# Sparse branch of a hybrid attention layer: the high and the low half of the values in one stationary matrix, instead of one after the other

## The chip, the cores and the metric

The kernel runs on one core of a Trainium2 chip. The metric is device time in microseconds (us) for one execution of the whole layer; lower is better. TensorE is called PE in the rows, its weight loads PEld, VectorE DVE, ScalarE ACT, GpSimd POOL and SyncE SP.

## The reference, cut to what matters

One layer on 1024 tokens of width 1024 has three causal attention branches (a, b, c). Branch b is the sparse one: an indexer picks 256 keys for each query, and the eight query heads share one set of keys and values of width 64.

```python
def dsa_attention(q, k, v, q_idx, k_idx, w_idx, slopes):   # q: (B,S,8,64); k,v: (B,S,64), shared by the heads
    ...
        logits = jnp.einsum('bqhd,bqkd->bhqk', qb, ks, preferred_element_type=F32) * scale
        ...
        p = jax.nn.softmax(logits, axis=-1)
        return jnp.einsum('bhqk,bqkd->bqhd', p.astype(vs.dtype), vs)
```

All of it is float32. The kernel gets close to that precision by writing a number as a rounded high half plus the rest as a low half, both of type fp32r, and multiplying the halves.

## The kernel before

`build_plan` writes out one list of steps, and every engine walks through that list in order, doing its own part of each step and waiting on semaphores for the others. So the order of the work on each engine is fixed by the list.

The sparse branch runs in the phase named b. Its loop, `softmax_run`, goes through 64 units: 8 heads, and for each head 8 blocks of 128 queries. Block number b (0 to 7) has b + 1 chunks of 128 keys, so a head has 36 chunks and the phase 288. The loop is a pipeline. Turn s of it issues, in this order:

- the scores of unit s (PE, lines 857 and 858, into one of two PSUM slots), and on DVE the bias and the row maximum (line 1494);
- the exponential of unit s - 1 (ACT, line 1179, into the tile pb);
- a piece of "fill": one block of 12 matmuls of the merge of branch a (lines 727 to 729, tiles hs, yah and yal against the weights w_hl), so that PE has work in between; `pump(0.95)` gives a little under one piece for each turn;
- the product of probabilities and values of unit s - 3, the step "pv";
- the transposes of unit s - 2, the step "turn" (PE, line 898): up to four chunks go into one PSUM bank, so units of more than four chunks (b = 4 to 7, half of them) use two banks.

After the transposes, ACT copies each bank into the high half of the tile ptb (line 1189), and DVE writes the low half and frees the bank (line 1502).

The banks for "pv" and "turn" come from a ring of two, bank2 and bank3, which alternate. In one turn of the loop "pv" takes one of them, the first group of "turn" the other, and the second group, where there is one, the bank of "pv" again. `claim` makes PE wait until the bank's last reader has freed it.

In "pv", `split_product` (lines 725 to 729) makes three matmuls for each chunk of keys: high values with high probabilities, high values with low probabilities, low values with high probabilities. The values are the stationary matrix (128 keys by 64), the transposed probabilities the moving one (128 keys by 128 queries). The result, 64 by 128, is copied to the tile yb by ACT (line 1207), which frees the bank.

Of the kernel before, what the change touches and what calls it, by code (L numbers as in the profile page):

```python
# [21 lines left out]
P = 128  # L22
# [3 lines left out]
TB = T // P  # L26
HALF = 512
HD = 64
# [15 lines left out]
COL, at = {}, 0  # L44
# [287 lines left out]
def hybrid_layer_kernel(nc, x, norm_g, w_in, b_forget, g_cq, w_uq, w_uq_idx, g_ckv, w_ukv, w_a, w_b, w_c, w_o, final_g,  # L332
# [3 lines left out]
    with ExitStack() as ctx:  # L336
# [19 lines left out]
        with ExitStack() as es:  # L356
            vb_low = sb("vb_low", [P, TB, HD], F32R, es)
        c_tables = sb("c_tables", [P, 9 * HD])
        band, pairs = c_tables[:, 0:2 * P], c_tables[:, 2 * P:3 * P]
# [13 lines left out]
        def at(kib, name, shape, dt=F32):  # L373

            with ExitStack() as es:
# [12 lines left out]
        uq_raw, ix_raw = at(90, "uq_raw", [P, 2, B_HEADS, HD]), at(94, "ix_raw", [P, 2, IDX_HEADS, IDX_DIM])  # L388
        ukv_raw, ones = at(96, "ukv_raw", [P, 2, HD]), at(96.5, "ones", [P, P])
        iq_st, bq_st, relu_t = at(40, "iq_st", [P, 2, T], F32R), at(32, "bq_st", [P, T], F32R), at(86, "relu_t", [P, 2, T])  # L390

        v_st = at(48, "v_st", [P, 2, TB, HD], F32R)

# [5 lines left out]
             "a": [at(k, f"ka{k}", [P, 2, T], F32R) for k in (88, 56)]}  # L399
        V = {"c": [at(k, f"vc{k}", [P, TB, P]) for k in (32, 44)], "a": [at(k, f"va{k}", [P, TB, P]) for k in (68, 24)],  # L400
             "b": at(96, "vb", [P, TB, HD], F32R)}
        VT = {"c": at(48, "vtc", [P, T]), "a": at(72, "vta", [P, T])}
# [28 lines left out]
        kb_dram = nc.dram_tensor("kb_scratch", [P, 2, T], F32R, kind="Internal").ap()  # L431
        vb_dram = nc.dram_tensor("vb_scratch", [P, 2, TB, HD], F32R, kind="Internal").ap()
        m_dram = nc.dram_tensor("merged_scratch", [KC, P, T], F32, kind="Internal").ap()
# [18 lines left out]
        qk_high = sem("qk_high")  # L452
        v_high, p_high = sem("v_high"), sem("p_high")
        kv_spilled, q_spilled = sem("kv_spilled"), sem("q_spilled")
# [128 lines left out]
        @block.sync  # L583
        def _(sp):

            with nc.allow_non_contiguous_dma(reason="parameters, one value per partition"):
                sp.dma_start(gn[:], norm_g[0].rearrange("(k p) -> p k", p=P)).then_inc(consts_in, 16)
                sp.dma_start(gq[:, 0:2], g_cq[0].rearrange("(k p) -> p k", p=P)).then_inc(consts_in, 16)
                sp.dma_start(gq[:, 2:3], g_ckv[0].rearrange("(k p) -> p k", p=P)).then_inc(consts_in, 16)
                sp.dma_start(bf[:], b_forget[0].rearrange("(h o) -> h o", o=1)).then_inc(consts_in, 16)  # L590
            for i in range(TB):
                sp.dma_start(xn[:, i, :], x[0, i * P:(i + 1) * P, :]).then_inc(x_in[i], 16)
            sp.dma_start(uq_raw[:].rearrange("p k h d -> p k (h d)"),
                         w_uq[0].rearrange("(k p) n -> p k n", p=P)).then_inc(pw_in, 16)
            sp.dma_start(ix_raw[:].rearrange("p k h d -> p k (h d)"),
                         w_uq_idx[0].rearrange("(k p) n -> p k n", p=P)).then_inc(pw_in, 16)
            sp.dma_start(ukv_raw[:].rearrange("p a d -> p (a d)"), w_ukv[0]).then_inc(pw_in, 16)
# [12 lines left out]
            sp.wait_ge(stored, 16 * TB)  # L610

        @block.gpsimd
        def _(pool):
# [35 lines left out]
            for kind, a in plan:  # L649
                if kind == "phase":  # L650
# [15 lines left out]
                    if a["name"] == "b":  # L666
                        pool.dma_start(khb[:], kb_dram).then_inc(kv_in, 16)
                        pool.dma_start(V["b"][:], vb_dram[:, 0]).then_inc(kv_in, 16)
                        pool.dma_start(vb_low[:], vb_dram[:, 1]).then_inc(kv_in, 16)
                    if a["name"] == "b_merge":  # L670
# [53 lines left out]
        def _(pe):  # L724
# [7 lines left out]
            for kind, a in plan:  # L732
# [36 lines left out]
                elif kind == "rms_sum":  # L769
# [3 lines left out]
                    for th, u in enumerate(a["u"]):  # L773
                        claim(pe, u)
                        for c in range(a["n"]):
                            ins = pe.matmul(bank[u[0]][:], ones[:], c_tmp[:, c, th * HALF:(th + 1) * HALF],
                                            start=c == 0, stop=c == a["n"] - 1)
                        ins.then_inc(bank_full[u[0]], 1)
# [62 lines left out]
                elif kind == "logits":  # L841
# [5 lines left out]
                    if br == "b" and a["b"] == 0:  # L847
                        pe.wait_ge(kv_in, 48)
                        pe.wait_ge(qb_in[a["h"] % 2], 16 * (a["h"] // 2 + 1))
# [51 lines left out]
                elif kind == "pv":  # L901
# [9 lines left out]
                    if a["br"] == "b":  # L911
                        o = bank[a["pv"][0]][0:HD, 0:P]
                        for grp in a["groups"]:
                            pt = PT["b"][:, grp["tp"] % 2]
                            for j in range(grp["nc"]):
                                c = grp["c0"] + j
                                ins = split_product(o, V["b"][:, c, :], vb_low[:, c, :], pt[:, 0, j, :], pt[:, 1, j, :],
                                                    c == 0, c == n - 1)
                    else:
# [71 lines left out]
        def _(act):  # L991
# [26 lines left out]
            for kind, a in plan:  # L1018
# [78 lines left out]
                elif kind == "b_v":  # L1097
                    u = a["u"][0]
                    full(act, u)
                    A(v_st[:, 0].rearrange("p b d -> p (b d)"), bank[u[0]][:], ACTF.Copy).then_inc(v_high, 1)  # L1100
                elif kind in ("b_q", "i_q"):
# [92 lines left out]
                elif kind == "pv":  # L1194
# [3 lines left out]
                    if br == "b":  # L1198
                        y, src = Y[br][HD * a["hh"]:HD * a["hh"] + HD, ch, :], bank[a["pv"][0]][0:HD, 0:P]
                    else:  # L1200
# [74 lines left out]
        def _(dve):  # L1275
# [71 lines left out]
            for kind, a in plan:  # L1347
                if kind == "phase":
# [5 lines left out]
                    if a["name"] == "x":  # L1354
                        v.memset(ones[:], 1.0).then_inc(ones_ready, 1)
                        dve.wait_ge(pool_consts, 2)
# [85 lines left out]
                elif kind == "b_v":  # L1442

                    dve.wait_ge(v_high, 1)
                    b = a["u"][0][0]
                    v.tensor_tensor(v_st[:, 1].rearrange("p b d -> p (b d)"), bank[b][:],
                                    v_st[:, 0].bitcast(F32).rearrange("p b d -> p (b d)"), ALU.subtract).then_inc(bank_free[b], 1)
                elif kind == "b_k":
# [169 lines left out]
```

## Time and profile before

| what | value |
|---|---|
| median of 3 runs | 1655.65 us (1654.85 to 1657.71) |
| the profiled execution | 1651.43 us, of which its span (first to last instruction) 1649.6 us |
| PE busy in the span | 1525.3 us, 92% |
| DVE busy | 971.2 us, 59% |
| ACT busy | 640.3 us, 39% |
| loop of the sparse branch | about 1059 to 1366 us from the span's start |
| granted TensorE clock, mean of the span | 0.979 |

Busy times of different engines lie side by side and do not add up to the span. A granted clock of 1.00 means the higher of TensorE's two levels (2.4 GHz), 0.50 the lower (1.2 GHz).

### The profile page before, as it was taken

What the parts mean: (1) busy time and instruction counts of PE and PEld (TensorE: products, weight loads), DVE (VectorE), ACT (ScalarE), POOL (GpSimd) and SP (SyncE); (2) the same over time, 40 slices, a digit from 0 to 9 for tenths busy, and PEclk for the clock granted to TensorE, in tenths of its full rate; (3) what the DMA queues carried; (4) which work ended last, traced back from release to release, by engine and by line L of the source; (5) the groups of instructions that cost most, each with busy time, mean ns of one, the idle gap of its engine ahead of it and who ended that gap; (6) DMA issues with size and microseconds to landing.
All of it is one profiled execution on the core that took longest, in us unless ns stands there. A gap on an engine that the chain in (4) does not pass through costs nothing.

```text
span 1649.6 us, 21961 instructions
## 1 busy us (share of the span) xinstructions
PE 1525.3 (92%) x8266; PEld 1186.6 (72%) x8266; DVE 971.2 (59%) x1759; ACT 640.3 (39%) x1426; POOL 58.5 (4%) x100
## 2 busy tenths in 40 slices
PE   4789999999998889898999998899999999999898
PEld 3567766666666667777777776678888887788786
DVE  5457988778887999897322232455454454322533
ACT  5445644444444221111344546444444442211312
POOL 1300010000000000000000000000000000000000
PEclk9989989999999999999999999999999999999999
DMA  4111111111111111222211010311222222132332
GB/s 161 32 52 64 64 40 26 33 32 33 31 34 27 32 37 36 62 71 64 64 26 26 20 27 7 109 39 40 64 84 81 61 65 77 45 84 76 120 104 102
DMA packets 109848, 92.98 MB, mean 56 GB/s; under 512 B 10032, under 2 KB 97456, under 8 KB 109488
## 3 DMA queue, kind: packets, MB, share of 16 engines
q1 hardware_dynamic: 100816, 58.54, 13.4%
q0 software_dynamic: 8928, 33.03, 5.8%
q8 instruction: 67, 1.10, 0.3%
q14 instruction: 37, 0.30, 0.1%
HBM read 73.21 MB, written 18.35 MB: 56 GB/s over the span
## 4 chain that ended last, share of the span: by engine, by line
PE 76%; DVE 14%; ACT 5%; issue 3%; SPq 1%; DMA 0%; DVEq 0%; ACTq 0%; POOLq 0%
PE bank L727 20%; PE bank L729 18%; PE bank L728 18%; PE bank L898 5%; PE bank L925 3%; DVE score L1318 3%; DVE top L1317 3%; PE slot L882 2%; PE slot L872 2%; DVE score L1479 1%; DVE w_hl L1299 1%; PE slot L857 1%; PE slot L858 1%; PE slot L728 1%; PE slot L727 1%
## 5 line engine op out<-in xcount | busy, mean ns | idle before, releaser
L727 PE MATMUL bank<-hs,w_hl 128*128 128x512 f32 x1152 | 474.2, 412 | 31.7 <-DVE ms L1561 14.2
L729 PE MATMUL bank<-hs,w_hl 128*128 128x512 f32 x1152 | 456.3, 396 | 0.0
L728 PE MATMUL bank<-hs,w_hl 128*128 128x512 f32 x1152 | 455.8, 396 | 0.0
L727 PEld LDWEIGHTS bank<-hs,w_hl 128*128 128x128 f32 x1152 | 220.5, 191 | 94.1 <-issue 48.6
L729 PEld LDWEIGHTS bank<-hs,w_hl 128*128 128x128 f32 x1152 | 219.8, 191 | 48.9
L728 PEld LDWEIGHTS bank<-hs,w_hl 128*128 128x128 f32 x1152 | 220.9, 192 | 41.2 <-issue 0.8
L1299 DVE TENSOR_TENSOR w_hl<-w_raw,w_hl 128x512 fp32r<-128x512 f32 (+1 forms) x176 | 121.2, 691 | 192.9 <-ACT w_hl L1015 189.4
L1015 ACT ACTIVATE w_hl<-w_raw 128x512 fp32r<-128x512 f32 (+1 forms) x176 | 109.2, 622 | 203.2 <-PE bank L729 200.7
L1317 DVE MAX8 top<-score 128x8 f32<-128x384 f32 (+5 forms) x192 | 170.9, 890 | 2.4
L1318 DVE MATCH_REPLACE8 score<-top,score 128x384 f32<-128x384 f32 (+5 forms) x192 | 168.1, 875 | 0.0
L1502 DVE TENSOR_TENSOR ptb<-bank,ptb 128x512 fp32r<-128x512 f32 (+2 forms) x96 | 50.5, 554 | 139.1 <-ACT ptb L1189 139.1
L1494 DVE CUSTOM_DVE_ANT_0 slot<-slot,negc 128x128 f32<-128x128 f32 (+7 forms) x64 | 47.4, 781 | 90.4 <-PE slot L886 90.2
L1207 ACT ACTIVATE yb<-bank 64x128 f32<-64x128 f32 x64 | 17.2, 269 | 149.8 <-PE bank L729 149.8
L1192 ACT ACTIVATE pta<-bank 128x512 f32<-128x512 f32 (+1 forms) x80 | 41.3, 553 | 66.3 <-PE bank L898 65.8
L727 PE MATMUL bank<-ptb,vb 128*64 128x128 f32 x288 | 54.9, 223 | 4.1 <-DVE ptb L1502 4.1
L1254 ACT ACTIVATE tm<-bank 128x512 f32<-128x512 f32 x48 | 28.7, 598 | 67.9 <-PE bank L729 67.9
L728 PE MATMUL bank<-ptb,vb 128*64 128x128 f32 x288 | 54.9, 225 | 0.0
L729 PE MATMUL bank<-ptb,vb_low 128*64 128x128 f32 x288 | 54.8, 224 | 0.0
L1494 DVE CUSTOM_DVE_ANT_0 slot<-slot,bmc 128x128 f32<-128x128 f32 (+1 forms) x96 | 32.3, 374 | 38.2 <-PE slot L872 25.9
L1192 ACT ACTIVATE ptc<-bank 128x256 f32<-128x256 f32 (+1 forms) x48 | 23.2, 484 | 67.8 <-PE bank L898 67.7
L925 PE MATMUL bank<-pta,va 128*64 128x128 f32 x576 | 38.5, 278 | 11.1 <-ACT pta L1192 11.1
L1179 ACT ACTIVATE pb<-slot,nmax 128x128 f32<-128x128 f32 (+3 forms) x64 | 47.5, 742 | 2.9 <-DVE nmax L1494 2.9
(274 smaller groups left out, 2449.4 us busy)
## 6 DMA issues: line engine op xcount, KB each, us to landing
w_raw<-in_w_in_dram SPq DMA_DIRECT2D x142, 256.0 KB, 2.8
merged_scratch<-ms POOLq DMA_DIRECT2D x16, 512.0 KB, 3.5
ms<-merged_scratch POOLq DMA_DIRECT2D x16, 512.0 KB, 3.9
xn<-in_x_dram SPq DMA_DIRECT2D x8, 512.0 KB, 6.5
qb_scratch<-bq_st POOLq DMA_DIRECT2D x8, 512.0 KB, 2.9
qb<-qb_scratch POOLq DMA_DIRECT2D x8, 512.0 KB, 4.5
w_raw<-in_w_o_dram SPq DMA_DIRECT2D x16, 256.0 KB, 3.9
w_raw<-in_w_c_dram SPq DMA_DIRECT2D x8, 256.0 KB, 2.6
```

What stands on the lines that cost most here:

```text
L727: pe.matmul(out_, wh, mh, start=start, stop=False)
L728: pe.matmul(out_, wh, ml, start=False, stop=False)
L729: return pe.matmul(out_, wl, mh, start=False, stop=stop)
L898: ins = pe.transpose(bank[grp["use"][0]][:, j * P:(j + 1) * P], PR[a["br"]][:, row, c * P:(c + 1) * P], ident[:])
L925: ins = pe.matmul(bank[a["pv"][0]][cols, 0:P], V[a["br"]][a["ch"] % 2][:, first + c, cols], PT[a["br"]][:, t, j, :], start=c == 0, stop=c ...
L1015: A(dst, src, ACTF.Copy).then_inc(w_high, 1)
L1192: A(PT[a["br"]][:, grp["tp"] % 4, 0:n, :].rearrange("p c q -> p (c q)"), bank[b][:, 0:n * P], ACTF.Copy).then_inc(bank_free[b], 1)
L1299: v.tensor_tensor(lo, src, hi.bitcast(F32), ALU.subtract).then_inc(w_low, 1)
L1317: then(v.max(top8[:], score_of(i)))
L1318: then(v.match_replace(score_of(i), top8[:], score_of(i), TAKEN))
L1494: v.tensor_tensor_reduce(o, o, logit_bias(a, hh), -slope, 0.0, ALU.add, ALU.min, stats_of(a, hh)[0]).then_inc(logit_ready, 1)
L1502: v.tensor_tensor(lo, bank[b][:, 0:n * P], hi.bitcast(F32), ALU.subtract).then_inc(bank_free[b], 1)
```

## The change

The two halves of the values are stored side by side, so that one stationary matrix of 128 columns holds high (columns 0 to 63) and low (64 to 127) of a chunk. A chunk then takes two matmuls: this matrix with the high probabilities, and the same matrix with the low ones. The output has 128 rows: the upper 64 are the high values' part, the lower 64 the low values' part (which now has the product of the two low halves in it as well). On eviction, ACT copies the half of the output that lies on the other partitions into yb, and then DVE adds the half that lies on yb's own partitions to it and frees the bank. The DVE instruction is placed in the step "pv", between the fill and the turn. The scratch copy in DRAM has the new layout and is loaded by one DMA instead of two; some small tiles move to other places in SBUF.

```diff
-        vb_dram = nc.dram_tensor("vb_scratch", [P, 2, TB, HD], F32R, kind="Internal").ap()
+        vb_dram = nc.dram_tensor("vb_scratch", [P, TB, 2, HD], F32R, kind="Internal").ap()
...
-                        pool.dma_start(V["b"][:], vb_dram[:, 0]).then_inc(kv_in, 16)
-                        pool.dma_start(vb_low[:], vb_dram[:, 1]).then_inc(kv_in, 16)
+                        pool.dma_start(vb[:], vb_dram).then_inc(kv_in, 16)
...
-                        pe.wait_ge(kv_in, 48)
+                        pe.wait_ge(kv_in, 32)
...
-                        o = bank[a["pv"][0]][0:HD, 0:P]
+                        o = bank[a["pv"][0]][:, 0:P]
                         for grp in a["groups"]:
                             pt = PT["b"][:, grp["tp"] % 2]
                             for j in range(grp["nc"]):
                                 c = grp["c0"] + j
-                                ins = split_product(o, V["b"][:, c, :], vb_low[:, c, :], pt[:, 0, j, :], pt[:, 1, j, :],
-                                                    c == 0, c == n - 1)
+                                both = vb[:, c].rearrange("p a d -> p (a d)")
+                                pe.matmul(o, both, pt[:, 0, j, :], start=c == 0, stop=False)
+                                ins = pe.matmul(o, both, pt[:, 1, j, :], start=False, stop=c == n - 1)
...
                     if br == "b":
-                        y, src = Y[br][HD * a["hh"]:HD * a["hh"] + HD, ch, :], bank[a["pv"][0]][0:HD, 0:P]
+
+                        other = HD * (1 - a["hh"])
+                        A(Y[br][HD * a["hh"]:HD * a["hh"] + HD, ch, b * P:(b + 1) * P],
+                          bank[a["pv"][0]][other:other + HD, 0:P], ACTF.Copy).then_inc(y_half, 1)
+                        continue
...
+                elif kind == "pv" and a["br"] == "b":
+                    dve.wait_ge(y_half, a["unit"] - steps["pv"][-1]["unit"] + B_HEADS * TB)
+                    own = slice(HD * a["hh"], HD * a["hh"] + HD)
+                    y = Y["b"][own, a["ch"], a["b"] * P:(a["b"] + 1) * P]
+                    v.tensor_tensor(y, bank[a["pv"][0]][own, 0:P], y, ALU.add).then_inc(bank_free[a["pv"][0]], 1)
```

Two places in the order of the instructions show it. The first is PE in one turn of the loop, at the end of "pv" of a unit with six chunks (output bank2) and in the transposes of a unit with seven; shapes are those of the output, and waits are on semaphores. Before:

```order
L727 MATMUL bank2<-ptb,vb 64x128
L728 MATMUL bank2<-ptb,vb 64x128
L729 MATMUL bank2<-ptb,vb_low 64x128
L898 MATMUL bank3<-ident,pb 128x128 [waits bank_free3,slot_free]
L898 MATMUL bank3<-ident,pb 128x128 x3
L898 MATMUL bank2<-ident,pb 128x128 [waits bank_free2]
L898 MATMUL bank2<-ident,pb 128x128 x2
```

And with the change:

```order
L916 MATMUL bank2<-ptb,vb 128x128
L917 MATMUL bank2<-ptb,vb 128x128
L896 MATMUL bank3<-ident,pb 128x128 [waits bank_free3,slot_free]
L896 MATMUL bank3<-ident,pb 128x128 x3
L896 MATMUL bank2<-ident,pb 128x128 [waits bank_free2]
L896 MATMUL bank2<-ident,pb 128x128 x2
```

The last chunk takes two matmuls instead of three, into all 128 rows of the bank. The fifth transpose waits for bank2, the bank of "pv", in both.

The second place is DVE around the same turn (the row on yb is the new one; ptb from bank3 and bank2 are the low halves of the two groups). Before:

```order
L1494 ISA slot0,nmax<-slot0,score 128x128 [waits slot_full]
L1494 ISA nmax 128x1
L1502 TENSOR_TENSOR ptb<-bank3,ptb 128x512 [waits p_high]
L1502 TENSOR_TENSOR ptb<-bank2,ptb 128x384 [waits p_high]
L1494 ISA slot1,nmax<-slot1,score 128x256 [waits slot_full]
```

And with the change:

```order
L1497 ISA slot0,nmax<-slot0,score 128x128 [waits slot_full]
L1497 ISA nmax 128x1
L1511 TENSOR_TENSOR yb<-bank2,yb 64x128 [waits y_half]
L1505 TENSOR_TENSOR ptb<-bank3,ptb 128x512 [waits p_high]
L1505 TENSOR_TENSOR ptb<-bank2,ptb 128x384 [waits p_high]
```

The new addition waits for ACT's copy, stands ahead of the low halves, and is what frees bank2 for the fifth transpose.

## Rows read from the trace of the kernel before

**Rows 1.** The page, busy time by engine: us, share of span, instructions

```profile
PE 1525.3 (92%) x8266; PEld 1186.6 (72%) x8266; DVE 971.2 (59%) x1759; ACT 640.3 (39%) x1426; POOL 58.5 (4%) x100
```

**Rows 2.** Busy time by engine in the loop of the sparse branch

```profile
core 0: us, PE busy (x) PEld busy (x) DVE busy (x) ACT busy (x) POOL busy (x), PEclk, DMA share, GB/s
1059.00:1366.00 307.00, 299.38 (x2084) 250.92 (x2083) 157.45 (x318) 138.65 (x349) 10.73 (x20) 1.00 0.22 65
```

**Rows 3.** PE's waits in the same stretch: us in total, times, longest

```profile
PE bank L727 <- DVE ptb L1502: 4.1, 5, 1.5
PE bank L964 <- DVE ptb L1502: 2.0, 2, 1.1
PE bank L898 <- ACT yb L1207: 0.9, 2, 0.5
PE slot L857 <- ACT pb L1179: 0.3, 1, 0.3
```

**Rows 4.** Timeline of one turn: start us, us, engine line op

```profile
1210.36 0.22 PE L727 MATMUL bank<-ptb,vb 128*64 128x128 f32 x1
1210.37 0.14 PEld L728 LDWEIGHTS bank<-ptb,vb 128*64 128x64 f32 x1
1210.42 0.23 PE L728 MATMUL bank<-ptb,vb 128*64 128x128 f32 x1
1210.42 0.14 PEld L729 LDWEIGHTS bank<-ptb,vb_low 128*64 128x64 f32 x1
...
1211.38 0.23 PE L729 MATMUL bank<-ptb,vb_low 128*64 128x128 f32 x1
...
1211.45 1.07 PE L898 MATMUL bank<-ident,pb 128*128 128x128 f32 x7
1211.65 0.27 ACT L1207 ACTIVATE yb<-bank 64x128 f32<-64x128 f32 x1 [2.45 <-PE bank L729]
```

**Rows 5.** Groups by shape in the stretch: count, busy us, mean ns, idle before

```profile
L727 PE MATMUL bank<-ptb,vb 128*64 128x128 f32 x288 | 54.9, 223 | 4.1 <-DVE ptb L1502 4.1
L728 PE MATMUL bank<-ptb,vb 128*64 128x128 f32 x288 | 54.9, 225 | 0.0
L729 PE MATMUL bank<-ptb,vb_low 128*64 128x128 f32 x288 | 54.8, 224 | 0.0
```

**Rows 6.** Timeline of weight loads of 128 columns, 24 products in a row

```profile
116.28 0.34 PEld L728 LDWEIGHTS bank<-ukv_hl,ckv_hl 128*128 128x128 f32 x1
...
116.35 0.40 PE L728 MATMUL bank<-ukv_hl,ckv_hl 128*128 128x64 f32 x1
...
121.19 0.33 PEld L727 LDWEIGHTS bank<-cq_hl,ix_hl 128*128 128x128 f32 x1
```

**Rows 7.** Busy time and granted clock (PEclk) of that stretch

```profile
116.00:121.20 5.20, 5.08 (x24) 5.08 (x25) 0.66 (x2) 0.00 (x0) 0.71 (x1) 0.50 0.74 264
```

**Rows 8.** Timeline of weight loads of 128 columns inside the sparse loop, with one matmul

```profile
1207.26 0.19 PEld L857 LDWEIGHTS slot<-khb,qb 128*128 128x128 f32 x1
...
1207.28 0.31 PE L857 MATMUL slot<-khb,qb 128*128 128x128 f32 x1
...
1207.37 0.19 PEld L858 LDWEIGHTS slot<-khb,qb 128*128 128x128 f32 x1
1207.48 0.19 PEld L727 LDWEIGHTS bank<-hs,w_hl 128*128 128x128 f32 x1
1207.59 0.19 PEld L728 LDWEIGHTS bank<-hs,w_hl 128*128 128x128 f32 x1
```

**Rows 9.** Timeline, transposes of one group: one chunk, and four

```profile
1109.47 0.29 PE L898 MATMUL bank<-ident,pb 128*128 128x128 f32 x1
...
1196.51 0.62 PE L898 MATMUL bank<-ident,pb 128*128 128x128 f32 x4
```

**Rows 10.** Timeline, ACT's copy and the DVE instruction that waited for it

```profile
1109.84 0.26 ACT L1189 ACTIVATE ptb<-bank 128x128 fp32r<-128x128 f32 x1
...
1110.13 0.29 DVE L1502 TENSOR_TENSOR ptb<-bank,ptb 128x128 fp32r<-128x128 f32 x1 [0.64 <-ACT ptb L1189]
```

**Rows 11.** The low halves (L1502): idle time of DVE before them, us and times

```profile
  ACT ptb L1189: 139.1, 61
```

More of the change, by code:

```diff
@@ L356, in hybrid_layer_kernel @@
         with ExitStack() as es:
-            vb_low = sb("vb_low", [P, TB, HD], F32R, es)
-        c_tables = sb("c_tables", [P, 9 * HD])
+            vb = sb("vb", [P, TB, 2, HD], F32R, es)
+        c_tables = sb("c_tables", [P, 16 * HD])
         band, pairs = c_tables[:, 0:2 * P], c_tables[:, 2 * P:3 * P]
@@ L388, in hybrid_layer_kernel @@
         uq_raw, ix_raw = at(90, "uq_raw", [P, 2, B_HEADS, HD]), at(94, "ix_raw", [P, 2, IDX_HEADS, IDX_DIM])
-        ukv_raw, ones = at(96, "ukv_raw", [P, 2, HD]), at(96.5, "ones", [P, P])
+        ukv_raw, ones = score[:, 28 * P:29 * P].rearrange("p (a d) -> p a d", a=2), score[:, 29 * P:30 * P]
         iq_st, bq_st, relu_t = at(40, "iq_st", [P, 2, T], F32R), at(32, "bq_st", [P, T], F32R), at(86, "relu_t", [P, 2, T])
-        v_st = at(48, "v_st", [P, 2, TB, HD], F32R)
+        v_st = at(48, "v_st", [P, TB, 2, HD], F32R)
         Y = {"c": at(0, "yc", [P, 6, T]), "a": at(0, "ya", [P, 4, T]), "b": at(64, "yb", [P, 4, T])}
@@ L399, in hybrid_layer_kernel @@
              "a": [at(k, f"ka{k}", [P, 2, T], F32R) for k in (88, 56)]}
-        V = {"c": [at(k, f"vc{k}", [P, TB, P]) for k in (32, 44)], "a": [at(k, f"va{k}", [P, TB, P]) for k in (68, 24)],
-             "b": at(96, "vb", [P, TB, HD], F32R)}
+        V = {"c": [at(k, f"vc{k}", [P, TB, P]) for k in (32, 44)], "a": [at(k, f"va{k}", [P, TB, P]) for k in (68, 24)]}
         VT = {"c": at(48, "vtc", [P, T]), "a": at(72, "vta", [P, T])}
@@ L452, in hybrid_layer_kernel @@
         qk_high = sem("qk_high")
-        v_high, p_high = sem("v_high"), sem("p_high")
+        v_high, p_high, y_half = sem("v_high"), sem("p_high"), sem("y_half")
         kv_spilled, q_spilled = sem("kv_spilled"), sem("q_spilled")
@@ L596, in _ @@
                          w_uq_idx[0].rearrange("(k p) n -> p k n", p=P)).then_inc(pw_in, 16)
-            sp.dma_start(ukv_raw[:].rearrange("p a d -> p (a d)"), w_ukv[0]).then_inc(pw_in, 16)
+            sp.dma_start(score[:, 28 * P:29 * P], w_ukv[0]).then_inc(pw_in, 16)
             for n, (src, _) in enumerate(loads):
@@ L775, in _ @@
                         for c in range(a["n"]):
-                            ins = pe.matmul(bank[u[0]][:], ones[:], c_tmp[:, c, th * HALF:(th + 1) * HALF],
+                            ins = pe.matmul(bank[u[0]][:], ones, c_tmp[:, c, th * HALF:(th + 1) * HALF],
                                             start=c == 0, stop=c == a["n"] - 1)
@@ L1099, in _ @@
                     full(act, u)
-                    A(v_st[:, 0].rearrange("p b d -> p (b d)"), bank[u[0]][:], ACTF.Copy).then_inc(v_high, 1)
+                    A(v_st[:, :, 0, :], bank[u[0]][:].rearrange("p (b d) -> p b d", b=TB), ACTF.Copy).then_inc(v_high, 1)
                 elif kind in ("b_q", "i_q"):
@@ L1354, in _ @@
                     if a["name"] == "x":
-                        v.memset(ones[:], 1.0).then_inc(ones_ready, 1)
+                        v.memset(ones, 1.0).then_inc(ones_ready, 1)
                         dve.wait_ge(pool_consts, 2)
@@ L1445, in _ @@
                     b = a["u"][0][0]
-                    v.tensor_tensor(v_st[:, 1].rearrange("p b d -> p (b d)"), bank[b][:],
-                                    v_st[:, 0].bitcast(F32).rearrange("p b d -> p (b d)"), ALU.subtract).then_inc(bank_free[b], 1)
+                    v.tensor_tensor(v_st[:, :, 1, :], bank[b][:].rearrange("p (b d) -> p b d", b=TB),
+                                    v_st[:, :, 0, :].bitcast(F32), ALU.subtract).then_inc(bank_free[b], 1)
                 elif kind == "b_k":
```

## The prediction

> **What bounds the kernel now.** I read the page first: PE is busy for 92% of the span, DVE for 59%, ACT for 39% [rows 1]. Shares over the whole span say little about one phase, so the next view is the busy time of the stretch that the change touches, the loop of the sparse branch: PE is busy for 299.4 of its 307 us at full clock, DVE for 157 and ACT for 139 [rows 2]. The list of waits of the same stretch says what PE waited for: 7.3 us in all, of which 4.1 + 2.0 us for the low halves of the probabilities and 0.9 us for ACT's copy of the output (line 1207), and nothing for a DMA [rows 3]. So in this phase the end is set by how long PE takes to get through its list; a us added to or taken from PE there moves the end by a us, and so does any new wait of PE. DVE's or ACT's own time does not count as long as PE doesn't wait for it. The last view is the timeline of one turn of the loop, which gives the pace of the products and the times between the engines [rows 4].
>
> **The products.** 64 units have 288 chunks, so 864 matmuls (3 x 288, [rows 5]) become 576. The busy time of these groups is no price, because the matmuls overlap: 223 ns each, yet in the timeline a new one starts every 60.6 ns. A unit of six chunks issues its first at 1210.36, and the transposes behind its 18 matmuls start at 1211.45, so 1.09 us / 18 [rows 4]. All 864 take 864 x 60.6 ns = 52.3 us. If the pace stayed, the 288 dropped ones would be worth 17.4 us.
>
> The pace does not stay, I think, because each matmul comes with a weight load of its own, also where the stationary matrix is the same as before (lines 727 and 728 both use the high values, and 728 loads them anew [rows 4]). The new matrix has 128 columns instead of 64. The trace has back-to-back loads of 128 columns of the same kind of data in two places. In the projection of the values, 24 products have 128 stationary and only 64 moving columns, so the stream through the array is half as long as in "pv"; still the loads start 213 ns apart (116.28 to 121.19 us, 23 intervals, [rows 6]), at a granted clock of 0.50 [rows 7], which is 107 ns at full clock. In the sparse loop itself, at full clock, loads of 128 columns around the scores of a block of 128 keys start at 1207.26, .37, .48 and .59, that is 110 ns apart [rows 8]. The 60.6 ns of "pv" is about what half a load takes. So I take it that a load of 128 columns sets the pace: 576 x 107 ns = 61.5 us or 576 x 110 ns = 63.4 us, against 52.3 us now. **That is 9 to 11 us more; I take +10.** The bounds are the present pace (-17 us) and load and stream one behind the other (+27 us, below).
>
> One rule of the Trainium skill speaks for the change here. Its page "TensorE: Matmul & The Clock Gate", section "Weight-path perf modes", says that a fast weight load comes on by itself when the stationary matrix has all 128 columns and its type is not FP32, and gives about twice the speed; only the new matrix has 128 columns. By that the loads would take no longer than now, and the products would fall by 17 us. The loads of [rows 6, 8] have 128 columns of fp32r data and take 107 and 110 ns, so by the trace the rule does not apply to this type.
>
> **The eviction.** ACT's copy is what it was, 64 partitions by 128 (0.27 us). New are 64 additions on DVE, and the bank is now free only after them. DVE has the time: it idles 139.1 us before the low halves, in 61 of 64 units, 2.3 us each [rows 11], and the addition stands exactly there. What counts is who waits for the bank. The first group of the transposes takes the other bank; the second group, in the 32 units with more than four chunks, takes this one, and it comes early. One transpose takes 0.29 us and four take 0.62, so each further one costs 0.11 us [rows 9]; seven should take 0.29 + 6 x 0.11 = 0.95 us but take 1.07 [rows 4]. So PE already waits 0.12 us there for ACT's copy, which ends at 1211.65 + 0.27 = 1211.92. There is no slack left: what is put behind this copy shows on PE in full. That is the step from ACT to DVE, 0.03 us (ACT's copy ends at 1110.10, DVE starts at 1110.13), and the addition; for it the nearest row is a subtraction of a bank and an SBUF tile of 128 by 128, 0.29 us [rows 10]. Together 0.32 us. Against it stands a little: the transposes will start some 0.11 us after the last product's start instead of 0.07 (1211.38 to 1211.45, [rows 4]), while ACT's copy follows the product as now; that leaves 0.28 us. **32 units x 0.28 us = +9 us**; bounds 32 x 0.32 = 10.2 us, and 30 x 0.28 = 8.4 us if the last two turns, where PE waits up to 1.5 us for the low halves anyway [rows 3], swallow theirs. Below nothing is excluded, since a bank can't come free sooner with more work behind the same copy. Queued behind the addition on DVE are the low halves, whose own inputs come later still (the transposes, then ACT), so nothing else becomes late that PE needs; the second group's low half comes up to 0.3 us later, and a product uses it only in the next turn, behind a fill block of 12 matmuls.
>
> **Nothing else.** One DMA less at the start of the phase is worth nothing, since PE waits for no DMA there [rows 3]. The other layout of the scratch tile and the moved small tiles change no count and no size of an instruction on the path.
>
> **The sum.** +10 for the loads, +9 for the bank: +19 us. On the profiled execution's own 1651.4 us that is 1670.4 us. The median of the runs shown is 1655.65 us, 4.2 us above that execution, and the forecast is for the median: 1655.65 + 19 = 1674.7 us, 1.1% slower.
>
> **The rivals.**
>
> - The loads hide as they do now (faster). Then -17.4 + 9 = -8 us, 1647 us. For it: now load and stream lie side by side at 60.6 ns, and nothing shows which of the two sets that. Against it: the 107 and 110 ns of [rows 6, 8]. The skill's rule on the fast load would give this case. The point from which it decides is a pace of (52.3 - 9) / 576 = 75 ns: below that the change gains. If the bank came free in time as well, so that the change did what it says, it would be -17 us, 1638 us.
> - Only the loads cost. If the addition came in time for the fifth transpose, it would be +10 us, 1666 us. Against it: the 0.12 us that PE waits there already.
> - Load and stream one behind the other. Then the 107 ns of [rows 6], put at full clock, hold a load and the stream of 64 columns, at most half of today's 60 ns; a load would be 77 ns and a product of "pv" 77 + 60 = 137 ns, 576 of them 79 us. That is 27 us more, with the bank 36 us: 1692 us. Against it: in [rows 8] there are streams of 128 columns between loads of 128, and the loads start 110 ns apart, not 137. A rule of the skill would give this case: the same page, section "Packing small matmuls", says that a load overlaps a matmul in flight only where the row groups differ, and here they are the same 128 rows. The 110 ns do not fit it.
> - DVE is late. In a turn with a large unit DVE also has the row maxima and the merge's tiles; if the addition stood behind them in many turns, the wait would double, +28 us or more, 1684 us. Against it: the idle 2.3 us.
>
> **How the numbers follow.** Both costs: 0.74. Only the loads: 0.08. Loads hidden: 0.06, and with the bank hidden too 0.02. In line: 0.02. DVE late: 0.08. The likeliest gives 1674.7 us. The range goes from 1663 us (only the loads, less the spread of the runs of 2 us) to 1684 us (DVE late), which leaves out the loads hidden and in line. A change of 0.2%, 3.3 us, is about what a measurement of this kernel can tell from none. Faster by more than that: 0.08; within: 0.02; slower: 0.90.
>
> **What the profile of the changed kernel would show.** The products of a unit of six chunks, 12 of them, take about 1.3 us from the first to the first transpose (now 1.09), and their loads start 107 to 110 ns apart. The transposes of seven chunks take about 1.35 us (now 1.07), with PE's wait for DVE's addition in the list of waits, about 32 times, and no longer for ACT's copy. PE's time in the loop rises by 19 us, and the stretches ahead of it and behind it keep theirs. The prediction is wrong if the products' loads start 60 ns apart, if transposes of more than four chunks take no longer than now, or if the difference lies in another phase.

## The result: 25 us slower, and the profile after

The changed kernel takes 1680.53 us (median of 4 runs, 1679.96 to 1683.51), the kernel before 1655.25 us (4 runs, 1654.73 to 1657.71). The ratio is 1.0155, with an interval of 1.0139 to 1.0171: slower by 25.3 us. The profiled execution of the changed kernel took 1679.96 us, its span 1678.2 us, at a mean granted clock of 0.974.

The page of the changed kernel has fewer matmuls on PE and more busy time ([rows 1] before). The groups are the addition (out <- in, shapes, count | busy us, mean ns | idle us before, with what ended it), the two products and the transposes:

```profile
PE 1544.7 (92%) x7978; PEld 1205.5 (72%) x7978; DVE 991.3 (59%) x1823; ACT 644.0 (38%) x1426; POOL 57.9 (3%) x99
...
L1511 DVE TENSOR_TENSOR yb<-bank,yb 64x128 f32<-64x128 f32 x64 | 18.5, 289 | 119.1 <-ACT yb L1200 119.1
...
L916 PE MATMUL bank<-ptb,vb 128*128 128x128 f32 x288 | 67.3, 271 | 3.7 <-DVE ptb L1505 3.7
...
L917 PE MATMUL bank<-ptb,vb 128*128 128x128 f32 x288 | 70.5, 283 | 0.0
...
L896 PE MATMUL bank<-ident,pb 128*128 128x128 f32 x288 | 51.1, 288 | 8.5 <-DVE yb L1511 8.5
```

So 64 additions of 289 ns are new on DVE, the products are 576 instead of 864 ([rows 5] before), and the transposes now have idle time ahead of them that the addition ends.

The next view is a turn like that of [rows 4]: the products of six chunks, then the transposes of seven, from the timeline of the changed kernel (start, duration, engine, line, operation, and in brackets the idle time before it and what ended it):

```profile
1221.58 0.22 PE L916 MATMUL bank<-ptb,vb 128*128 128x128 f32 x1
...
1222.59 0.19 PEld L916 LDWEIGHTS bank<-ptb,vb 128*128 128x128 f32 x1
1222.65 0.27 PE L916 MATMUL bank<-ptb,vb 128*128 128x128 f32 x1
1222.70 0.19 PEld L917 LDWEIGHTS bank<-ptb,vb 128*128 128x128 f32 x1
1222.76 0.28 PE L917 MATMUL bank<-ptb,vb 128*128 128x128 f32 x1
...
1222.87 0.62 PE L896 MATMUL bank<-ident,pb 128*128 128x128 f32 x4
1223.07 0.27 ACT L1200 ACTIVATE yb<-bank 64x128 f32<-64x128 f32 x1 [2.78 <-PE bank L917]
1223.37 0.29 DVE L1511 TENSOR_TENSOR yb<-bank,yb 64x128 f32<-64x128 f32 x1 [3.31 <-ACT yb L1200]
...
1223.72 0.55 PE L896 MATMUL bank<-ident,pb 128*128 128x128 f32 x3 [0.23 <-DVE yb L1511]
```

Twelve products take 1222.87 - 1221.58 = 1.29 us (18 took 1.09), and their loads start 0.11 us apart. The first four transposes run into the other bank; the fifth waits for the addition. That addition starts 0.03 us behind the end of ACT's copy (1223.07 + 0.27 = 1223.34) and ends at 1223.66, and the fifth transpose follows at 1223.72.

PE's waits in the loop, from 1061 to 1392 us (engine, line, what it waited for: us in total, times, longest), against [rows 3]:

```profile
PE bank L896 <- DVE yb L1511: 8.5, 31, 1.1
PE bank L916 <- DVE ptb L1505: 3.7, 5, 1.5
PE bank L963 <- DVE yb L1511: 1.5, 4, 0.4
PE bank L963 <- DVE ptb L1505: 1.4, 2, 0.7
```

The wait for ACT's copy (0.9 us) is gone, and one of 8.5 us for the addition has come. Line 963, eight matmuls of the step "share" that use the same ring of banks, waits 1.5 + 1.4 us where line 964 waited 2.0, and the products wait 0.4 us less for the low halves; together 0.5 us more. This list counts a wait only from the end of the instruction ahead, as the profile models that end (0.23 us in the turn above). By how much the fifth transpose is later is read from the starts, below, and is more.

What I did not expect stands at the end of the loop. The windows of the changed kernel (busy us and instructions of each engine, then the granted clock, the share of the DMA engines and GB/s):

```profile
1061.00:1381.00 320.00, 306.59 (x1758) 258.88 (x1757) 174.02 (x376) 140.51 (x346) 10.19 (x19) 1.00 0.21 60
1381.00:1395.00 14.00, 11.77 (x46) 10.38 (x47) 4.83 (x9) 2.37 (x5) 1.61 (x3) 0.52 0.15 52
```

and the same place in the kernel before, whose loop ends at 1365.7:

```profile
1356.00:1366.00 10.00, 7.00 (x82) 5.92 (x81) 4.48 (x8) 2.67 (x6) 0.54 (x1) 1.00 0.14 54
1366.00:1370.00 4.00, 3.77 (x17) 3.15 (x18) 1.16 (x2) 0.90 (x2) 1.07 (x2) 1.00 0.47 129
```

For 14 us the changed kernel's TensorE ran at the lower of its two levels; before, it kept the higher one there. The timeline of the changed kernel shows what lies in it:

```profile
1378.90 0.62 PE L896 MATMUL bank<-ident,pb 128*128 128x128 f32 x4
1379.75 0.55 PE L896 MATMUL bank<-ident,pb 128*128 128x128 f32 x3 [0.22 <-DVE yb L1511]
1381.51 0.30 PE L916 MATMUL bank<-ptb,vb 128*128 128x128 f32 x1 [1.22 <-DVE ptb L1505]
...
1384.16 0.41 PE L917 MATMUL bank<-ptb,vb 128*128 128x128 f32 x1
1384.38 2.01 PE L896 MATMUL bank<-ident,pb 128*128 128x128 f32 x8
1387.84 0.44 PE L916 MATMUL bank<-ptb,vb 128*128 128x128 f32 x1 [1.46 <-DVE ptb L1505]
...
1391.07 0.41 PE L917 MATMUL bank<-ptb,vb 128*128 128x128 f32 x1
1391.74 0.77 PE L725 MATMUL bank<-hs,w_hl 128*128 128x512 f32 x1 [0.26 <-issue]
1392.31 0.63 PE L726 MATMUL bank<-hs,w_hl 128*128 128x512 f32 x1
```

The 14 products of a seven-chunk unit take 2.87 us here (1381.51 to 1384.38) and 1.51 us at full clock. The last 16 start 213 ns apart, as the loads of [rows 6] did at the same clock. The matmuls of the phase behind take 0.63 us each, until the clock rises again at 1395.

**Where the time went.** I added up PE's time in the loop, from the start of one instruction to the start of the next, by kind of work (us; a wait counts with the work ahead of it, and the last two columns part the change into units at full clock and the rest):

| kind | before | after | change | at full clock | rest |
|---|---|---|---|---|---|
| products | 52.7 | 64.8 | +12.1 | +8.8 | +3.3 |
| transposes | 40.5 | 52.3 | +11.8 | +10.4 | +1.4 |
| fill blocks | 169.3 | 169.5 | +0.2 | | |
| scores | 41.6 | 41.4 | -0.2 | | |
| "share" | 2.8 | 2.8 | 0 | | |
| loop, first score to last product | 306.5 | 330.1 | +23.6 | +19.2 | +4.4 |

Products of 1 to 8 chunks take 0.17 to 1.735 us at full clock, before 0.18 to 1.445. Over a head they add up to 7.61 us against 6.51, and there are 8 heads: 60.9 against 52.1, +8.8. Transposes of 5, 6, 7 and 8 chunks take 0.94, 1.04, 1.145 and 1.26 us, before 0.61, 0.715, 0.83 and 0.935. Each takes 0.32 to 0.33 us more, in 32 units: +10.4. So the two costs come to 19.2 us. Of the other 4.4 us in the loop, 0.5 are the waits named above; some 4 lie at its end at the lower clock, 1.36 and 1.71 of them in the products of the last two units (2.87 against 1.51 us, 3.45 against 1.735). Another 1.7 us lie in the first nine matmuls behind the loop (3.8 instead of 2.1 us).

The spans differ by 28.6 us; the loop starts 1.7 us later (1060.96 against 1059.23), and the last 1.6 us lie further behind it, where 3 us at the lower clock from 1580 us fall in the changed kernel. Spells like that one come and go between runs of either kernel: the kernel before has none there in this profile, but its version with a fill rate of 0.91, further down, has one in the same phase (from 1556 us). Its loop starts at 1060.9 us there. So I put these 3.3 us down to the runs that were profiled. It fits that the profiled executions are 28.5 us apart and the medians only 25.3: the profiled execution of the kernel before is 3.8 us below its median, that of the changed kernel 0.6.

### The profile page after: what moved, and what is told of

Read it like the earlier page. It is cut to its first block, busy times and chain, and to the rows that moved or that the text cites. A ratio compares the mean times of both kernels' runs of the same rounds, so it can differ in the third digit from the quotient of the medians.

```text
span 1678.2 us, 21448 instructions
## 1 busy us (share of the span) xinstructions
PE 1544.7 (92%) x7978; PEld 1205.5 (72%) x7978; DVE 991.3 (59%) x1823; ACT 644.0 (38%) x1426; POOL 57.9 (3%) x99
## 4 chain that ended last, share of the span: by engine, by line
PE 75%; DVE 15%; ACT 5%; issue 3%; SPq 1%; DMA 0%; DVEq 0%; ACTq 0%; POOLq 0%
PE bank L725 18%; PE bank L726 17%; PE bank L727 17%; PE bank L896 4%; DVE score L1321 3%; PE bank L924 3%; DVE top L1320 3%; PE bank L917 2%; PE slot L880 2%; PE bank L916 2%; PE slot L870 2%; DVE score L1482 1%; DVE w_hl L1302 1%; PE slot L855 1%; PE slot L856 1%
## 5 line engine op out<-in xcount | busy, mean ns | idle before, releaser
L1511 DVE TENSOR_TENSOR yb<-bank,yb 64x128 f32<-64x128 f32 x64 | 18.5, 289 | 119.1 <-ACT yb L1200 119.1
L1200 ACT ACTIVATE yb<-bank 64x128 f32<-64x128 f32 x64 | 17.4, 271 | 163.7 <-PE bank L917 163.7
L916 PE MATMUL bank<-ptb,vb 128*128 128x128 f32 x288 | 67.3, 271 | 3.7 <-DVE ptb L1505 3.7
L917 PE MATMUL bank<-ptb,vb 128*128 128x128 f32 x288 | 70.5, 283 | 0.0
L1191 ACT ACTIVATE pta<-bank 128x512 f32<-128x512 f32 (+1 forms) x80 | 41.4, 553 | 67.2 <-PE bank L896 66.7
L916 PEld LDWEIGHTS bank<-ptb,vb 128*128 128x128 f32 x288 | 56.9, 198 | 7.9 <-DVE ptb L1505 5.5
L896 PE MATMUL bank<-ident,pb 128*128 128x128 f32 x288 | 51.1, 288 | 8.5 <-DVE yb L1511 8.5
L917 PEld LDWEIGHTS bank<-ptb,vb 128*128 128x128 f32 x288 | 57.0, 198 | 2.4
L1257 ACT ACTIVATE tm<-bank 128x512 f32<-128x512 f32 x48 | 28.6, 596 | 67.9 <-PE bank L727 67.9
```

The lines of the kernel that those rows point to most:

```text
L896: ins = pe.transpose(bank[grp["use"][0]][:, j * P:(j + 1) * P], PR[a["br"]][:, row, c * P:(c + 1) * P], ident[:])
L916: pe.matmul(o, both, pt[:, 0, j, :], start=c == 0, stop=False)
L917: ins = pe.matmul(o, both, pt[:, 1, j, :], start=False, stop=c == n - 1)
```

## Experiments

The theory after the result: the loads of 128 columns and the bank cost about 9 and 10 us, as their rows said, and some 6 us are a third cost, the clock at the end of the loop. Rivals: one of the two costs is larger than its term; or the 6 us are a matter of the run and go with any kernel. All ratios are to the kernel before on the same chip.

**Loads only.** The products of the changed kernel, without the addition: ACT copies the upper half and frees the bank. The low values' part is left out.

```diff
-                          bank[a["pv"][0]][other:other + HD, 0:P], ACTF.Copy).then_inc(y_half, 1)
+                          bank[a["pv"][0]][0:HD, 0:P], ACTF.Copy).then_inc(bank_free[a["pv"][0]], 1)
...
-                    v.tensor_tensor(y, bank[a["pv"][0]][own, 0:P], y, ALU.add).then_inc(bank_free[a["pv"][0]], 1)
```

> The change without its addition: two products of 128 stationary columns for each chunk, and ACT alone copies the upper half of the output and frees the bank (the low values' part is left out). Theory (the load of 128 columns sets the pace, the late bank is a cost of its own, and the rest is a spell of TensorE's lower clock at the end of the loop): the products start 111 ns apart, 9 us more than before; transposes of more than four chunks wait no longer than in the kernel before; 1664 us, or 1670 us if the clock falls at the end of the loop here too. Rival (the eviction with two steps is all of the cost, and products of 128 columns only look slower): 1655 us or less.

Measured: 1670.21 us against 1654.64, ratio 1.0105 (1.0084 to 1.0126), +15.6 us. Products start 111 ns apart. PE's waits in the loop:

```profile
PE bank L916 <- DVE ptb L1504: 4.1, 5, 1.5
...
PE bank L896 <- ACT yb L1199: 0.7, 2, 0.4
```

They are those of the kernel before. The windows show the spell of lower clock again:

```profile
1061.00:1371.00 310.00, 304.75 (x1761) 259.11 (x1759) 154.48 (x314) 137.51 (x346) 10.24 (x19) 1.00 0.21 63
1371.00:1386.00 15.00, 12.73 (x50) 11.17 (x51) 4.27 (x7) 2.37 (x5) 1.62 (x3) 0.55 0.29 109
```

So the loads and the spell come together, with no addition in the kernel. The loop takes 318.4 us, 11.9 more: 9 for the loads and 3 for the part of the spell inside the loop, the rest of which lies behind it.

**Bank only.** The kernel before, with DVE adding the same half of the bank to an unused tile behind ACT's copy and freeing the bank. The result of the addition is not used.

```diff
...
-                    A(y, src, ACTF.Copy).then_inc(bank_free[a["pv"][0]], 1)
+                    A(y, src, ACTF.Copy).then_inc(y_half if br == "b" else bank_free[a["pv"][0]], 1)
...
+                elif kind == "pv" and a["br"] == "b":
+                    dve.wait_ge(y_half, a["unit"] - steps["pv"][-1]["unit"] + B_HEADS * TB)
+                    v.tensor_tensor(tri_b[0:HD, :], bank[a["pv"][0]][0:HD, 0:P], ident[0:HD, :],
+                                    ALU.add).then_inc(bank_free[a["pv"][0]], 1)
```

> The kernel before with its three products of 64 columns, and only the eviction made longer: behind ACT's copy DVE adds the same half of the bank to another tile (its result is not used), and that frees the bank. Theory: each of the 32 units with more than four chunks loses 0.32 us at the fifth transpose, 10 us in all, 1665 us; the products keep 60 ns. If the clock falls at the end of the loop, some 5 us more. Rival (DVE's 64 additions cost by DVE's time or by delaying the low halves): more than 15 us, with PE waiting for the low halves too.

Measured: 1666.21 us against 1654.64, ratio 1.0071 (1.0056 to 1.0086), +11.6 us; the loop takes 317.3 us, 10.8 more. PE's waits:

```profile
PE bank L898 <- DVE tri_b L1506: 8.7, 32, 1.1
PE bank L727 <- DVE ptb L1502: 3.5, 5, 1.5
```

32 waits, as many as there are units with a second group. The granted clock is 1.00 to the loop's end. The bank alone costs what its term says, and it does not bring the spell.

**Two products of 64 columns.** The kernel before without its third product (the low values' part is left out).

```diff
-                                ins = split_product(o, V["b"][:, c, :], vb_low[:, c, :], pt[:, 0, j, :], pt[:, 1, j, :],
-                                                    c == 0, c == n - 1)
+                                pe.matmul(o, V["b"][:, c, :], pt[:, 0, j, :], start=c == 0, stop=False)
+                                ins = pe.matmul(o, V["b"][:, c, :], pt[:, 1, j, :], start=False, stop=c == n - 1)
```

> The kernel before without the third product of each chunk (the low values' part is left out): two products with 64 stationary columns, so 288 matmuls fewer and no other edit. Theory (PE's time in the loop is the end's): 288 x 60.6 ns less, 17 us, 1638 us, which is what the change would have been worth at the old pace with a free bank. Rival (something other than PE takes over): less than half of that.

Measured: 1639.65 us against 1654.64, ratio 0.9911 (0.9896 to 0.9926), -15.0 us; the loop takes 16.9 us less. Of the 17.4 us that 288 dropped matmuls are worth at 60.6 ns, the loop shows nearly all. Some 3 us at the lower clock just behind the loop (1351 to 1354 us, 0.53) are one place where the difference between 16.9 and 15.0 can have gone: the first nine matmuls there take 3.7 us instead of 2.1.

**Two products of 96 columns.** The kernel of "loads only", with only the first 96 of the 128 columns (the low values' part is left out as there).

```diff
-                        o = bank[a["pv"][0]][:, 0:P]
+                        o = bank[a["pv"][0]][0:96, 0:P]
...
-                                both = vb[:, c].rearrange("p a d -> p (a d)")
+                                both = vb[:, c].rearrange("p a d -> p (a d)")[:, 0:96]
```

> The change without its addition, as above, with the stationary matrix cut to its first 96 columns (the low values' part is left out). Theory (the pace is the load's and goes with its columns): products about 83 ns apart, 576 x 83 = 48 us against 52 us before, so 4 us less than before: 1651 us. Rival (the slower pace comes with the second half of the output rows or with anything that is not proportional to columns): 111 ns as with 128 columns, 1664 us, or 60 ns, 1638 us.

Measured: 1653.02 us (10 runs) against 1654.64, ratio 0.9994 (0.9981 to 1.0007), no difference. The loads in its timeline:

```profile
1205.54 0.16 PEld L917 LDWEIGHTS bank<-ptb,vb 128*96 128x96 f32 x1
1205.62 0.16 PEld L916 LDWEIGHTS bank<-ptb,vb 128*96 128x96 f32 x1
1205.71 0.17 PEld L917 LDWEIGHTS bank<-ptb,vb 128*96 128x96 f32 x1
1205.79 0.17 PEld L916 LDWEIGHTS bank<-ptb,vb 128*96 128x96 f32 x1
1205.88 0.17 PEld L917 LDWEIGHTS bank<-ptb,vb 128*96 128x96 f32 x1
```

They start (1205.88 - 1205.54) / 4 = 85 ns apart. The moving columns are 128 in all three kernels, so the pace follows the stationary columns: 60.6 ns for 64, 85 for 96, 111 for 128. The rows of the output change with them, but what is written does not set the pace: at the lower clock 128 stationary columns took 213 ns with 64 moving columns [rows 6] and with 128 (the last 16 products of the changed kernel). 576 x 85 ns is 49 us, 3.3 less than before; the loop takes 2.9 us less.

**Fill rate 0.91, in both kernels.** In the changed kernel the last two turns of the loop have no fill block, and PE waits there. A lower rate leaves more pieces for the end.

```diff
-                 for h in range(B_HEADS) for b in range(TB)], {}, 0.95)
+                 for h in range(B_HEADS) for b in range(TB)], {}, 0.91)
```

> The changed kernel with one number altered: 0.91 instead of 0.95 pieces of fill for each turn of the loop, so that blocks of the merge are still there in its last turns. Theory (the 14 us at the lower clock at the loop's end come from the last turns, in which PE has only short products and waits): no stretch at the lower clock there, and the waits of 1.2 to 1.5 us for the low halves gone; 6 + 3 us less than the changed kernel, 1672 us. Rival (the lower clock comes from the slower products as such, wherever the fill stands): the clock falls all the same, 1678 us.

> The kernel before with the same number altered, 0.91 for 0.95. Its loop had no stretch at the lower clock, so by the theory only the two waits of 1.5 us in the last turns go: 3 us less at most, 1652 us, or no difference where turns without a block in the middle of the loop wait instead.

Measured: with the change 1680.44 us (1674.13 to 1682.68) against 1655.51, ratio 1.0135 (1.0115 to 1.0154); in the kernel before 1655.75 against 1655.51, ratio 1.0003 (0.9991 to 1.0014). So it gives nothing in either, and the waits for the low halves, which I expected to go, are still there (4.0 us with the change, 4.4 in the kernel before). But the one profiled execution of the changed kernel is the run of 1674.13 us, and its loop's end is at full clock:

```profile
1061.00:1370.00 309.00, 295.64 (x1699) 249.81 (x1698) 166.91 (x363) 136.89 (x337) 9.68 (x18) 1.00 0.20 60
1370.00:1386.00 16.00, 13.86 (x92) 11.80 (x92) 8.98 (x16) 5.79 (x13) 0.54 (x1) 1.00 0.22 63
```

The other four runs took 1678.89 to 1682.68 us at mean clocks of 0.973 to 0.975, this one 0.978. It is the same program, some 6 us apart, with a higher mean clock in the faster run; whether the other four had the spell at the loop's end was not profiled. This profile has no spell near 1580 us either, so its time is not to be set against the median of the kernel before. What can be compared is loop with loop at this fill rate, as both profiles have the clock at 1.00 through it: 323.7 us with the change and 304.4 without, +19.4 us. So without the spell the change costs the loop its two terms and little else.

**Scores between products and transposes, in both kernels.** The scores of the next unit are issued behind the products and ahead of the transposes, so that the fifth transpose comes later than the addition.

```diff
-            if s < n:
-                units[s].update(S=nxt("S"), L=nxt("L"), unit=nxt("unit"))
-                units_seen.append(units[s])
-                plan.append(("logits", units[s]))
+            for i in ([0, 1] if s == 0 else []):
+                units[i].update(S=nxt("S"), L=nxt("L"), unit=nxt("unit"))
+                units_seen.append(units[i])
+                plan.append(("logits", units[i]))
...
                 plan.append(("pv", units[s - 3]))
+            if 1 <= s < n - 1:
+                units[s + 1].update(S=nxt("S"), L=nxt("L"), unit=nxt("unit"))
+                units_seen.append(units[s + 1])
+                plan.append(("logits", units[s + 1]))
```

> The changed kernel with the scores of the next unit moved between the products and the transposes, so that ACT's copy and DVE's addition run beside them. Theory (the bank is late by a fixed time after the products): the fifth transpose no longer waits, 32 x (0.32 + 0.12) us = 14 us less than the changed kernel, 1667 us, the products at 111 ns as before. Rival (DVE is busy with the row maximum of these scores when the addition is due, or PE waits for a slot): less than 5 us gained.

> The kernel before with the same move of the scores. Theory: the 0.12 us that each of 32 units waits for ACT's copy go, 4 us less, 1651 us, faster than both kernels. Rival (the later low halves, behind the row maximum on DVE, or a slot not yet free make PE wait): no gain, or slower.

Measured: with the change 1674.35 us against 1655.51, ratio 1.0104 (1.0089 to 1.0120), some 6 us better than the changed kernel's 25; in the kernel before 1656.68 us, ratio 1.0003 (0.9991 to 1.0014), no gain. PE's waits in the loop of the first:

```profile
PE bank L920 <- DVE ptb L1509: 6.3, 5, 1.6
PE slot L859 <- ACT pb L1182: 2.4, 3, 0.9
PE bank L967 <- DVE ptb L1509: 2.0, 2, 1.0
PE bank L900 <- DVE yb L1515: 0.5, 2, 0.2
```

The wait for the addition fell from 8.5 to 0.5 us, and the transposes from 52.3 to 43.0, so the bank was the cause of that wait. About half of that was lost elsewhere, and the loop fell by 4.9 us only. The fill blocks rose from 169.5 to 174.9 us and the scores fell from 41.4 to 38.3, 2.3 us more together; the two go together, since the time up to a block now counts with the transposes. The products rose by 1.9 us. Among the waits, those for the low halves rose from 3.7 to 6.3 us, and 2.4 us for a score slot came. The blocks stand behind the transposes now, and there the second matmul of a block starts 314 ns after the first (median of 53). In the changed kernel it starts 230 to 233 ns after it behind a score matmul of 256 to 512 columns, and 282 behind one of 128. I read this as the block's first weight load lying open where the matmul ahead is short; no run tests it by itself. The lower clock at the loop's end (1378 to 1392 us) stayed. My expectation of a gain in the kernel before missed in the same places: 2.5 us less in the transposes and 3.3 in the scores, 4.9 more in the blocks and 2.5 in the products.

**Kept busy, in both kernels.** Six matmuls of 512 columns, whose result is not used, ahead of the products in each of the two turns at the loop's end.

```diff
+            if s > n:
+                step("warm", u=use(0), n=6)
             if s >= 3:
...
+                elif kind == "warm":
+                    claim(pe, a["u"])
+                    for i in range(a["n"]):
+                        ins = pe.matmul(bank[0][:], khb[:, 0, 0:P], khb[:, 1, 0:HALF], start=True, stop=True)
...
```

> The changed kernel with six extra matmuls of 512 columns (their result is not used) ahead of the products in each of the last two turns of the loop, where PE waits 1.2 and 1.5 us for the low halves; 1.4 us each, so hardly any time of their own. Theory (of the 25 us, 19 are loads and bank, and 6 the lower clock from the last turns on, which starts when PE has waits among short products): no stretch at the lower clock, 1675 us. Rival (the lower clock is not tied to these waits): the clock falls there or elsewhere in most runs, 1680 us.

> The kernel before with the same extra matmuls. It has no stretch at the lower clock in its profile, so by the theory there is nothing to win: 1655 us, within 2 us; by the rival too, so this run only shows what the extra matmuls cost by themselves.

Measured: with the change 1676.67 us (1673.30 to 1681.94) against 1654.54, ratio 1.0122 (1.0103 to 1.0142); in the kernel before 1655.53, ratio 1.0006 (0.9994 to 1.0018), where the matmuls lie in waits of PE and the loop takes 306.4 us as before. With the change the clock is 1.00 at the loop's end. The profiled run is the slowest of the five, with other spells at the lower clock: 10 us from 940 us, and 3 us from 1107 us. The runs overlap those of the changed kernel beside it, so the 2.5 us between the medians say little.

**The changed kernel once more**, on the chip of these two.

> The changed kernel as it is, beside the two others on the same chip, for the times and the granted clock of more runs. Theory: its runs have a mean granted clock near 0.974, against 0.977 to 0.979 in most runs of the kernel before, 1680 us; a run in which the clock does not fall would take 1674 us. Rival: the time does not go with the clock.

Measured: 1679.17 us (1677.17 to 1679.91), ratio 1.0141 (1.0123 to 1.0160), +24.6 us. Its profile has the spell at the loop's end again, 1384 to 1394 us at 0.53. So it is no accident of the first profile.

**Loads only, kept busy.** The edits of "loads only" and "kept busy" together (the low values' part is left out), to see the spell apart from the bank.

> The change without its addition (ACT alone copies the upper half and frees the bank; the low values' part is left out), with the six extra matmuls in each of the last two turns. Without them this kernel took 1670.2 us, 15.6 us more than before, with a stretch of 14 us at the lower clock at the loop's end. Theory (loads 9 us, the rest the clock): no such stretch, 1664 us. Rival (the wider products cost more than their pace in the loop shows, and the clock is chance): 1668 us or more.

Measured: 1665.68 us (6 runs) against 1656.14, ratio 1.0060 (1.0044 to 1.0076), +9.5 us, where "loads only" had +15.6. The loop takes 315.7 us, 9.1 more than before. Its windows, with the same place as in "loads only" in the second row:

```profile
1061.00:1366.00 305.00, 300.68 (x1734) 256.11 (x1733) 153.11 (x312) 135.47 (x342) 10.20 (x19) 1.00 0.22 62
1366.00:1381.00 15.00, 14.54 (x90) 12.16 (x90) 4.99 (x9) 3.57 (x8) 1.61 (x3) 1.00 0.26 98
```

With the clock at 1.00 there, the loads cost the 9 us of their term, and the 6 us are gone although twelve matmuls were added.

## Why the prediction was right in its two terms and 6 us short

- **PE sets the end in the loop: held.** Its time there rose by 23.6 us, and the median by 25.3.
- **The products: held, 1.2 us too high.** Forecast: 576 at 107 to 110 ns, +10 us. Measured at full clock: 111 ns, +8.8 us. The difference is not in the pace but in how a unit starts and ends: the first two products start 0.06 us apart, because the second load is ready by then, so n products take some (n - 0.5) x 0.11 us (1.29 us for 12). "Loads only, kept busy" gives +9.5 us for the same term. "Two of 64" shows that at the old pace the dropped products would have been worth 15 to 17 us. The rule that the Trainium skill has on its page "TensorE: Matmul & The Clock Gate", section "Weight-path perf modes", would have given those; the trace does not agree with it for fp32r data, since 128 columns take 111 ns against 60.6 for 64.
- **The bank: held, 1.4 us too low.** Forecast: 0.32 us less 0.04, +9 us. Measured: 0.32 to 0.33 us in 32 units, +10.4 us, just above the upper bound of 10.2; "bank only" alone gives 10.8 in the loop. The addition took 289 ns and its distance to the copy was 0.03 us, as priced. What failed is the deduction of 0.04 us. The transposes do start later behind the last product (1222.76 to 1222.87), but so does ACT's copy: a product of 128 columns lasts 0.28 us where one of 64 took 0.23, so the copy starts 0.31 us behind the start of the last product (1222.76 to 1223.07) and not 0.27 ([rows 4]).
- **"Nothing else", and the stretches behind that keep theirs: this step failed.** The sum had two terms, 19 us, and measured they are 19.2; that they agree so closely is luck, as the misses of 1.2 and 1.4 us have opposite signs. The third term, some 6 us for the lower clock at the end of the loop (some 4 in it, 1.7 behind it), was not in it. [rows 2] gave the loop at 1.00, and I took that for a property of the place and not of the work in it.
- **The rivals.** Loads hidden falls with 111 ns, in line (137 ns) too. "Only the loads" falls with 31 waits for the addition. DVE late falls with 0.32 us for each unit, and not twice that.

What stays open is why the clock falls there. In the profiles it lies at the loop's end in the kernels with two products for each chunk: 14 and 10 us in the changed kernel (two profiles), 14 in "loads only" and in the changed kernel with the scores between, two spells of 3 us in "two of 96" (from 1362.9 and from 1369.8 us), and one of 3 us just behind the loop in "two of 64". It is absent in all five profiles of kernels with three products: the kernel before, "bank only", and the kernel before at fill rate 0.91, with the scores between and kept busy. It is absent too with two products in both "kept busy" kernels and in the profiled run at fill rate 0.91. So it does not go with the wait for the bank. It goes with the missing third product, which "two of 64" and "two of 96" lack too, and it was longer with 128 columns. In both kernels PE waits 1.2 to 1.5 us ahead of the products of the last two units; the changed kernel then has 14 and 16 matmuls where the kernel before has 21 and 24. No run has three products of 128 columns, and most kernels have a single profile here, so how much the width adds to the missing product is not shown. In the changed kernel itself the removal by "kept busy" could not be seen in the time, since the other spells moved between the runs. A DVE addition that frees the bank before ACT's copy, and values and probabilities with their parts exchanged, were not tried. No version here that computes the whole reference is faster than the kernel before.

## What to carry to other kernels

Back-to-back small matmuls are priced by their stationary columns: two loads of 128 took longer than three of 64, so going from 64 to 128 columns pays here only if it saves more than 45% of the matmuls (1 - 60.6 / 111). Before a second engine is put behind an eviction, look at who waits for the bank and whether that wait is already above zero; if it is, every ns of the addition is paid. And when an edit takes matmuls out of a stretch in which PE also waits, give the lower clock a term of its own in the range: here it was some 6 us of 25.

## What the runs showed of the hardware that was not expected

- Back-to-back products start 60.6, 85 and 111 ns apart with 64, 96 and 128 stationary columns and 128 moving ones, at the higher clock, and 213 ns apart with 128 columns at the lower one. The loads overlap with the matmuls beside them: with 128 columns each load shows 0.19 us in its row and each matmul 0.27 to 0.28, at a pace of 0.11 us.
- A stretch of 10 to 14 us at the lower clock lay at a loop's end where PE was busy for most of the time (11.77 of 14 us), and cost some 6 us. Twelve matmuls of 512 columns, put into waits there in "loads only", took it away: 1.0105 became 1.0060.
- The second matmul of a block of 512-column matmuls starts 230 to 233 ns after the first behind a score matmul of 256 to 512 columns, 282 ns behind one of 128 columns (the changed kernel), and 314 ns behind a transpose (the same with the scores between). A reordering that took 9.3 us off the transposes moved the loop by only 4.9 us and the median by some 6.
